# A hybrid causal layer on eight cores: a down chunk that joins halfway, weight requests in fours, and block 4's first scaling moved among gate chunks

## What was changed

It has three parts. In the first side-by-side run of a down projection in tile 1, two of the three output chunks do the first half of their products, then the third chunk does its first half, then all three do the second half together. Block 4's eight applies are put one behind each gate chunk of block 2, in place of after the gate stage. In the last block of the out projection and of the last down projection, GpSimd requests four weight units before the first pair, and one more behind each of the chunks 4 to 7, in place of one behind each of the eight.

```diff
-            def side_by_side(groups, b, nk, rhs, ready, halo=0, order=None, after=None):
+            def side_by_side(groups, b, nk, rhs, ready, halo=0, order=None, after=None, late=0):
                 order = order or tuple(range(nk))
-                for i, k in enumerate(order):
-                    for name, S, u in groups:
+                early, half = groups[:len(groups) - late], nk // 2
+                steps = [(i, early) for i in range(half)] + [(i, groups[-late:]) for i in range(half if late else 0)]
+                for i, now in steps + [(i, groups) for i in range(half, nk)]:
+                    k = order[i]
+                    for name, S, u in now:
                         lhs = w_at(u, nk)
...
                         if gi == 0:
-                            side_by_side([(("dn", pi, oc, S), S, unit(t, DN0[pi] + oc)) for oc in ocs], S, nk, g_at, ready)
+                            side_by_side([(("dn", pi, oc, S), S, unit(t, DN0[pi] + oc)) for oc in ocs], S, nk, g_at,
+                                         ready, late=(0, 1)[t])
...
                     elif bi == 1:
                         mids = {k: (k,) for k in range(8)}
                         what = ("mix", 3)
+                    else:
+                        mids = {k: (k,) for k in range(8)}
+                        what = ("mix", 4)
...
                 gate_stage(t)
-                if t == 0:
-                    applies("mix", 4, range(8))
             applies("fin", LASTB, range(8))
...
             def pairs_stage(t, kind):
                 blks = TILES[t]
                 for bi, b in enumerate(blks):
+                    if bi == len(blks) - 1:
+                        weights(4)
                     for oc in range(8):
...
-                        if bi == len(blks) - 1:
+                        if bi == len(blks) - 1 and oc > 3:
                             weights(1)
```

## The computation

```python
def layer(r, p, ...):
    h = rmsnorm(r, g_mix)
    proj = h @ w_in                       # 1024 -> 2048: u | B | C | h
    y_pool, pool_new = pool_mix(u, ...)   # trailing means over 2, 4, 8, 16 rows, then w_pool
    conv_y, conv_new = causal_dwconv(cg * hv, conv_prev, conv_w, conv_b)
    y_conv = bg * conv_y
    r = r + jnp.concatenate([y_pool, y_conv], axis=-1) @ w_out
    h2 = rmsnorm(r, g_ffn)
    up, ffn_new = causal_dwconv(h2 @ w_up, ffn_prev, ffn_conv_w, ffn_conv_b)
    a, v = jnp.split(up, 2, axis=-1)      # 2 x 2816
    r = r + (jax.nn.silu(a) * v) @ w_down
    gate = jax.nn.sigmoid(rmsnorm(r, g_ple) @ w_ple_gate)
    r = r + gate * (p @ w_ple_proj)
# one such layer, then y = rmsnorm(r, g_final); everything is fp32
```

## Where the time went without the edit

| | |
|---|---|
| time, median of 3 runs | 822.21 us (821.79 to 822.23) |
| profiled execution: its time, span of its slowest core | 821.78 us, 820.2 us |
| TensorE (PE) busy | 792.8 us (97%) |
| VectorE (DVE) busy | 557.6 us (68%) |
| ScalarE (ACT) busy | 352.6 us (43%) |
| GpSimd (POOL) busy | 318.5 us (39%) |
| granted TensorE clock, mean of the cores | 0.992 to 0.995 |
| TensorE idle before 50 us | 13.1 us |
| TensorE idle after 808 us | 11.35 us |
| TensorE idle from 497 to 516 us, and from 618 to 626 us | 0.46 us, 0.57 us |

### One profiled run, no edit

How to read it: one execution, slowest core, us unless ns; L and a number is a source line. 1 busy time by engine, 2 the same in 40 slices (tenths; PEclk the granted TensorE clock), 3 DMA queues, 4 the chain that set the end, 5 groups by cost and what they waited for, 6 DMA issues and landing times.

```text
span 820.2 us, 12657 instructions; the slowest of 8 cores (819.6 to 820.2 us)
## 1 busy us (share of the span) xinstructions
PE 792.8 (97%) x4128; PEld 771.7 (94%) x4128; DVE 557.6 (68%) x821; ACT 352.6 (43%) x580; POOL 318.5 (39%) x409
## 2 busy tenths in 40 slices
PE   4899999999999999999999999999999999999994
PEld 3799999999999999999999999999999999999993
DVE  3577746977655774577755768686787876677556
ACT  2523334555203552455546564315552142355464
POOL 2110125254412442244445575225255155255452
PEclk9999999999999999999999999999999999999997
DMA  9853344364362326343355319795477957657634
GB/s 263 256 163 101 108 137 106 100 180 129 114 227 73 108 78 171 87 137 121 103 156 153 95 52 262 207 253 140 128 215 233 308 160 191 195 161 218 164 84 167
DMA packets 36063, 129.29 MB, mean 158 GB/s; under 512 B 4224, under 2 KB 6912, under 8 KB 35232
## 3 DMA queue, kind: packets, MB, share of 16 engines
q0 software_dynamic: 30928, 107.38, 46.3%
q1 hardware_dynamic: 5072, 21.10, 8.2%
HBM read 119.44 MB, written 9.88 MB: 158 GB/s over the span
## 4 chain that ended last, share of the span: by engine, by line
PE 88%; DVE 7%; issue 2%; ACT 2%; DMA 1%; DVEq 0%; SPq 0%; ACTq 0%
PE PS L588 69%; PE PS L574 14%; DVE SCR L1173 4%; PE PS L614 3%; PE PS L743 2%; DVE H L1019 1%; DMA R<-xT 1%; DVE R L1019 0%; PE PS L652 0%; DVE SCR L1043 0%; ACT SCR L911 0%; ACT PS L815 0%; DVE SCR L1034 0%; ACT H L810 0%; ACT PS L829 0%
## 5 line engine op out<-in xcount | busy, mean ns | idle before, releaser
L588 PE MATMUL PS<-H,WS 128*128 128x418 f32 (+3 forms) x2560 | 494.7, 351 | 0.7 <-ACT SCR L843 0.5
L588 PEld LDWEIGHTS PS<-H,WS 128*128 128x128 f32 x2560 | 477.7, 188 | 8.3 <-issue 2.7
L1173 DVE SCALAR_TENSOR_TENSOR SCR<-PS,VEC,SCR 128x832 f32<-128x832 f32 (+3 forms) x288 | 247.2, 872 | 74.0 <-ACT SCR L911 57.6
L1370 POOL TENSOR_TENSOR GB<-SCR 128x832 fp32r<-128x832 f32 (+3 forms) x72 | 112.2, 1559 | 201.2 <-DVE SCR L1173 123.8
L1307 POOL DMA_DIRECT2D WS<-wst x204 | 111.8, 552 | 181.9 <-PE PS L588 109.7
L911 ACT ACTIVATE SCR<-PS,VEC 128x832 f32<-128x832 f32 (+3 forms) x144 | 125.4, 877 | 114.9 <-PE PS L588 114.7
L588 PE MATMUL PS<-GB,WS 128*128 128x416 f32 (+1 forms) x712 | 137.6, 350 | 0.0
L588 PEld LDWEIGHTS PS<-GB,WS 128*128 128x128 f32 x712 | 132.9, 188 | 0.8
L574 PE MATMUL PS<-GB,WS 128*128 128x416 f32 (+1 forms) x488 | 95.4, 350 | 0.6 <-DVE SCR L1173 0.6
L574 PEld LDWEIGHTS PS<-GB,WS 128*128 128x128 f32 x488 | 90.7, 188 | 2.1 <-issue 1.5
L1019 DVE SCALAR_TENSOR_TENSOR H<-R,VEC,PS 128x416 fp32r<-128x416 f32 (+1 forms) x104 | 61.4, 639 | 42.2 <-ACT PS L829 42.2
(11 more groups left out here) (76 smaller groups left out, 390.1 us busy)
## 6 DMA issues: line engine op xcount, KB each, us to landing
WS<-wst POOLq DMA_DIRECT2D x188, 512.0 KB, 5.2
yT<-R SPq DMA_DIRECT2D x4, 1664.0 KB, 8.9
WS<-wst POOLq DMA_DIRECT2D x16, 384.0 KB, 3.7
R<-xT SPq DMA_DIRECT2D x2, 1664.0 KB, 9.8
R<-xT SPq DMA_DIRECT2D x6, 416.0 KB, 8.0
R<-xT SPq DMA_DIRECT2D x3, 832.0 KB, 11.3
GB<-pT POOLq DMA_DIRECT2D x5, 416.0 KB, 3.7
SCR<-xT SPq DMA_DIRECT2D x1, 1664.0 KB, 12.0
```

Source lines behind the costliest of these rows:

```text
L588: ins = e.matmul(PS[:, homes.bank[name] + bi, 0:BN[c] + halo], lhs[:, k, :], rhs(c, k), start=k == 0, stop=k == nk - 1)
L1173: e.scalar_tensor_tensor(out=scr(A, S), in0=psv(bk, S, 2 - d, n + 2 - d), scalar=vcol(FW + 44 * (2 - d) + c), in1=scr(A, S), op0=ALU.mult, ...
L1370: e.tensor_tensor(out=g_wide(S, j - PARTS[pi][0]), in0=scr(A, S), in1=scr(V, S), op=ALU.mult).then_inc(pool_done, POOL.tick("g", j, S))
```

## Timing with the edit

New time over old: 0.9986, so close to no change.

The changed kernel takes 821.08 us, the kernel before 822.14 us (medians of the same 22 rounds); the ratio is 0.9986 with a 95% interval of 0.9979 to 0.9992, so it is faster by 0.14%.

A forecast was written before the change was run, and what follows sets the result against it. The prediction took TensorE to bound the kernel; removing two waits, 0.6 + 0.46 = 1.06 us off 822.21, gave 821.15, stated as 821.2 us with a range of 820.4 to 822.2 us.

The forecast's parts named there:

- TensorE bounds the kernel: Whole kernel: TensorE busy 792.8 of 820.2 us, most idle time at start and end, where the change does nothing.
- the wait for the third chunk's bank: Tile 1's first down projection: TensorE's one wait for VectorE's up taps, 0.6 us, should go.
- the wait at the change of tiles: Change of tiles: TensorE's wait for ScalarE's copies, 0.46 us, should go as the pooling sums can begin earlier.
- nothing on the path is added: Whole kernel: the change only removes waits, 1.06 us off 822.21, and adds nothing on the path.
- its way to a slower kernel: Block 2's gate chunks: VectorE cannot take 5.34 us of applies, holds TensorE's banks, 826.5 us; slower by over 0.2%: chance 0.08.
- the requests in fours touch nothing that matters: Weight requests: they touch no listed wait; pairs behind four requests are needed only two chunks or more later.
- TensorE waits for no weights: TensorE's waits: none is for weights, so the requests in fours touch no listed wait.

The follow-up runs named there:

- the slower taps without the late chunk: Kernel before with three VectorE products ahead of the up taps freeing the third chunk's second bank, tile 1's first down projection: 825.66 and 825.73 us, ratio 1.004.

## Review

### Why the prediction was right, and where its sum was not

**The main cause: two stops of TensorE went, and one smaller one came.** The kernel went from 822.14 to 821.08 us. TensorE's path from the start of its 201st product to that of its last, mean of eight cores, went from 750.28 to 749.15 us, so by 1.13 us. Of that, 0.84 us came from the late third chunk in tile 1's first down projection and 0.68 us from the earlier applies, at the start of tile 1's conv stage; 0.48 us was lost at the end of block 2's gate chunks, and the requests in fours gave 0.09 us: 0.84 + 0.68 - 0.48 + 0.09 = 1.13. Alone, the three parts shortened the path by 0.82, 0.21 and 0.09 us, together 1.12: they add up, and nothing was given back further on. The 0.09 is no more than the paths of the cores of one execution differ by (0.10 to 0.26 us); the other three terms are the same on every core to 0.05 us.

**Right: that TensorE bounds the kernel and only its few waits between start and end can move the time, so the effect stays under 0.2%.** The forecast was 821.2 us with 820.4 to 822.2.

**Right in mechanism, too small in size: the wait for the third chunk's bank, taken at 0.6 us.** With the late chunk alone the stretch around it fell by 0.84 us. In the kernel before, the list counts idle time from the modelled end of the last product, 0.35 us behind its start, though the next product would have started 0.19 us behind it. From start to start the gap before was 0.93 us; without the wait it is 0.19; that is 0.74 us, and the product behind it starts another 0.08 us sooner. That this is a matter of when the bank is asked for was shown with 2.2 us of added work on VectorE ahead of the taps that free it: without the late chunk TensorE stopped for 2.83 us, with it for 0.62. The prediction said that the chunk asks some 3 us later, by the 8.27 us of 43 products; it is 12 products, 2.26 us.

**Right in mechanism, too small in size: the wait at the change of tiles, taken at 0.46 us.** The step was that ScalarE's copies stood behind VectorE's pooling sums, and these behind block 4's applies. With the applies moved the copies stood 1.28 us behind the sums and not 3.94, and TensorE's wait went. With the applies moved alone the stretch fell by 0.68 us, for the same reason as above: a start-to-start gap of 0.80 us became 0.19, and the next one 0.26 to 0.19.

**Wrong: "nothing on the path is added".** The applies among block 2's gate chunks stand ahead of the pair additions on VectorE, and the pair addition of chunk 5 feeds the statistic product behind the last chunk. The apply of chunk 5 took 2.50 us, the pair addition ended 0.48 us behind the start of the gate products ahead of the statistic product, where it had ended 0.07 us before it, and TensorE slipped by 0.48 us. The prediction had this as its way to a slower kernel, but as all or nothing: VectorE cannot take 5.34 us more there, 826.5 us. It asked only whether VectorE has room in the stage, and there was room; what failed was the order of two operations in one chunk. With each apply put behind the pair addition of its chunk, and nothing else changed, the slip was gone, the path fell by another 0.48 us to 748.67, and the kernel came to 0.9979 of the time before (0.997 to 0.9988), against 0.9986 (0.9979 to 0.9992) for the change as it was made.

**So the total came out this close by luck: two errors cancel.** Removed: 1.52 us and not 1.06. Added: 0.48 and not 0. The net, with the requests, is 1.13.

**Right: that the requests in fours touch nothing that matters.** Alone they gave a ratio of 1.0 (0.9991 to 1.0009). That TensorE waits for no weights holds for the slowest core's list of the kernel before, from which it was read. Three other cores list a wait of 2.4 to 2.5 us for weights at the 9th product, and two one of 0.6 to 0.7 us in the last gate stage; the paths of those two, 750.18 and 750.29 us, are no longer than the mean of 750.28.

### What to carry to other kernels

Several output chunks side by side ask for all their banks in the first few products; if the last bank is still being read out, let its chunk join halfway and use the products of the others as the delay. Before moving work into an engine's free time, look not only at how much room there is but at which operation it will stand ahead of, and put it behind the one that another engine waits for. A short wait in the list of a pipelined engine can be worth more than it says (0.84 us for 0.57 here, 0.68 for 0.46), and one that hides under the last product's modelled end is not listed at all: compare starts.

### What the runs showed of the hardware

**An operation of VectorE can stand still while GpSimd works.** In the changed kernel's timeline (core 4) a gate product's readout that takes one operand from PSUM runs its 0.59 us beside a GpSimd addition, and the apply behind it, with both tensors in SBUF, takes 2.50 us where others take 0.63:

```profile
493.63 1.12 POOL L1393 TENSOR_TENSOR R<-SCR,R 128x416 f32<-128x416 f32 x1
493.80 0.59 DVE L1264 SCALAR_TENSOR_TENSOR SCR<-SCR,PS 128x416 f32<-128x416 f32 x1 [0.24 <-ACT SCR L951]
494.30 2.50 DVE L1024 SCALAR_TENSOR_TENSOR H<-SCR,VEC,RS 128x408 fp32r<-128x408 f32 x1
494.67 0.57 POOL L1313 DMA_DIRECT2D WS<-wst  x1
...
495.26 1.09 POOL L1393 TENSOR_TENSOR R<-SCR,R 128x416 f32<-128x416 f32 x1
```

It ends at 496.80, 0.45 us behind the second addition. With each apply moved behind the pair addition of its chunk it was the pair addition, also with both operands in SBUF, that took 2.45 us and ended 0.45 us behind a GpSimd addition. The Trainium skill, page "SBUF — State Buffer", section "SBUF: two separate sides", says that VectorE and GpSimd share a pair of ports as an exclusive lock, taken by a VectorE operation with two inputs in SBUF against a GpSimd one that reads SBUF, and that the loser blocks for the whole instruction. The trace agrees that the apply is held, with 2.50 against 0.63 us, but it is held for longer than one instruction of GpSimd: the first addition ended at 494.75. Why it did not go on in the gap between the two additions, where GpSimd requested weights for 0.57 us, no run here shows.

**A stop can cost more than its length.** Where TensorE stopped for 2.83 us (the slower taps without the late chunk), the 43 products behind the stop took 9.79 us instead of 8.27. The windows of core 3 (us, then busy time of TensorE, its weight loads, VectorE, ScalarE and GpSimd; granted clock, DMA share, GB/s) show why:

```profile
620.00:625.00 5.00, 2.81 (x15) 2.44 (x14) 4.38 (x9) 2.15 (x6) 3.05 (x3) 1.00 0.65 209
625.00:630.00 5.00, 4.37 (x15) 4.29 (x16) 3.34 (x7) 0.54 (x1) 2.17 (x3) 0.66 0.45 156
630.00:635.00 5.00, 5.00 (x29) 4.99 (x28) 0.21 (x1) 0.00 (x0) 1.01 (x2) 1.00 0.62 210
```

The granted clock is 0.66 in the 5 us behind the stop, so for part of it TensorE ran at 1.2 in place of 2.4 GHz, and some products there start 0.34 us apart in place of 0.19; that is 1.52 us more, on top of 2.26. It is not the stop's length alone that decides. On core 5 of the same execution a stop of 2.84 us left the clock at 1.00, and the 43 products took 8.26 us:

```profile
642.76 8.26 PE L575 MATMUL PS<-GB,WS 128*128 128x408 f32 x43 [2.84 <-DVE SCR L1179]
```

What sets core 5 apart from the other seven, which all show a lower clock behind the stop, no run here shows; cores 4 and 5 both had a lower granted clock earlier in that execution, and core 4 shows the fall. The stops of 0.57 and 0.62 us left the clock at 1.00. The Trainium skill, page "TensorE: Matmul & The Clock Gate", section "What's actually happening", says that a clock gate sets the array's rate by how busy it has been of late; the trace agrees on seven cores, with 0.66 behind a stop of 2.83 us on core 3, and core 5 shows no such fall.
